# The pooling's small products one by one between other units

## The edit

The four PM units of a span stood in a row in `UNITS`: for span 0 behind the second pair of gate units, for span 1 ahead of the first output projection, for spans 2 and 3 behind the 21st UP unit of spans 0 and 1. Now span 0's stand behind each of the four U units of span 1, span 1's behind the last four branch units of span 0, and those of spans 2 and 3 behind UP units 20 to 23. Nothing else in the file differs; `BANK`, `FREED`, `DONE` and `SLOTS` are worked out from the list.

```diff
 for _p in range(2):
     for _kind in ("T1", "Q", "K", "V", "U"):
-        _add(_kind, _p, 4)
+        if _p and _kind == "U":
+            for _i in range(4):
+                UNITS.append(("U", _p, _i, 0))
+                UNITS.append(("PM", 0, _i, 0))
+        else:
+            _add(_kind, _p, 4)
 for _p in range(NP):
     for _dc in range(9):
         if _dc < 8:
             UNITS.append(("GA", _p, _dc, 0))
             UNITS.append(("GB", _p, _dc, 0))
-        if _p == 0 and _dc == 1:
-            _add("PM", 0, 4)
         if _dc:
             for _k, _kind in enumerate(("BP", "BS")):
                 UNITS.append((_kind, _p, _dc - 1, 0))
+                if _p == 0 and _dc >= 7:
+                    UNITS.append(("PM", 1, 2 * (_dc - 7) + _k, 0))
                 if _dc >= 7 and _p + 2 < NP:
                     UNITS.append(("T1", _p + 2, 2 * (_dc - 7) + _k, 0))
-    if _p == 0:
-        _add("PM", 1, 4)
     for _t in range(4):
         _add("O", _p, 2, _t)
...
     for _f in range(32):
         UNITS.append(("UP", _p, _f, 0))
-        if _f == 20 and _p + 2 < NP:
-            _add("PM", _p + 2, 4)
+        if 20 <= _f < 24 and _p + 2 < NP:
+            UNITS.append(("PM", _p + 2, _f - 20, 0))
```

## The computation

```python
proj = jnp.einsum('bsd,de->bse', h, w_in)           # u_pool | q | k | v
...
win_sum = csg[:, hi] - csg[:, lo]                   # windows 2, 4, 8, 16
pooled = win_sum / count - uf[:, :, c0:c1]
outs.append(jnp.einsum('bsc,cd->bsd', pooled.astype(u.dtype), w_pool_mix[g]))
...
y_pool = jnp.einsum('bsc,cd->bsd', multiscale_pool(u_pool, w_pool_mix, pool_scale), w_br_pool)
y_sb = jnp.einsum('bsc,cd->bsd', o_sb, w_br_sb)
merged = gates[..., :D_MODEL] * y_pool + gates[..., D_MODEL:] * y_sb
mix = jnp.einsum('bsd,de->bse', merged, w_out)
...
a = jnp.square(jax.nn.relu(jnp.einsum('bsd,df->bsf', h2, w_up)))
ff = jnp.einsum('bsf,fd->bsd', a, w_down)
```

## Baseline

| what | value |
|---|---|
| three timed runs | 1256.11, 1184.57 and 1263.28 us; median 1256.11 us |
| the profiled execution, time / span of its slowest core | 1184.43 us / 1182.9 us |
| TensorE matmul busy | 1022.1 us, 86% |
| VectorE busy | 684.8 us, 58% |
| ScalarE busy | 587.3 us, 50% |
| GpSimd busy | 404.0 us, 34% |
| chain that ended last, by engine | PE 57%, DVE 16%, DMA 11%, issue 8%, ACT 5% |

### One profiled run, no edit

One profiled execution on the slowest core, in us unless ns is written; L12 is line 12 of the kernel. 1 busy time (PEld: TensorE's weight loads), 2 busy tenths in 40 slices (PEclk: granted clock), 3 DMA queues, 4 the chain that ended last, 5 costly groups with the idle time before them and its releaser, 6 DMA issues.

```text
span 1182.9 us, 20397 instructions; the slowest of 8 cores (1168.8 to 1182.9 us)
## 1 busy us (share of the span) xinstructions
PE 1022.1 (86%) x6352; PEld 479.1 (40%) x6352; DVE 684.8 (58%) x897; ACT 587.3 (50%) x1064; POOL 404.0 (34%) x431
## 2 busy tenths in 40 slices
PE   3787887988898888799989986996999988969996
PEld 1243333443344443344444443443444433434442
DVE  2276586849864465478796556554776563353301
ACT  3464654654554445456656553446665642263211
POOL 0034353233244465333334545550334462200003
PEclk9898998999899998899999998997999998979998
DMA  8904796787574738933665454462221414924441
GB/s 195 248 18 81 155 193 127 248 161 160 126 144 95 172 87 228 268 113 111 193 149 172 107 144 142 151 241 73 108 107 72 144 54 126 301 90 143 143 142 71
DMA packets 29864, 171.65 MB, mean 145 GB/s; under 512 B 4288, under 2 KB 4288, under 8 KB 16192
## 3 DMA queue, kind: packets, MB, share of 16 engines
q1 hardware_dynamic: 23184, 129.32, 32.1%
q0 software_dynamic: 6576, 41.03, 21.5%
HBM read 173.62 MB, written 37.75 MB: 179 GB/s over the span
## 4 chain that ended last, share of the span: by engine, by line
PE 57%; DVE 16%; DMA 11%; issue 8%; ACT 5%; POOL 1%; DVEq 1%; POOLq 0%; ACTq 0%; SPq 0%
PE pd L479 16%; PE pd L484 15%; PE pd L461 7%; DVE RR L720 6%; PE pt L432 4%; PE pd L450 3%; DMA WS<-w_down 3%; PE pd L469 3%; PE pz L406 3%; DMA WS<-w_gb 2%; PE po L419 2%; PE pd L474 2%; DMA WS<-w_in 2%; DMA WS<-wbf 2%; PE pd L453 2%
## 5 line engine op out<-in xcount | busy, mean ns | idle before, releaser
L720 DVE TENSOR_TENSOR_SCAN RR<-pz,RR,MSK 128x512 f32<-128x512 f32 x192 | 235.6, 1269 | 103.8 <-ACT pz L536 102.5
L824 POOL TENSOR_TENSOR AA<-RR 128x1024 bf16<-128x1024 f32 (+3 forms) x160 | 265.9, 1662 | 8.7 <-DVE RR L720 2.6
L479 PE MATMUL pd<-H,WS 128*128 128x512 bf16 x1024 | 238.4, 389 | 11.0 <-DVE ATB L779 5.7
L484 PE MATMUL pd<-WS,ATB 128*128 128x512 bf16 x1024 | 240.6, 390 | 7.8 <-DMA WS<-w_down 7.8
L536 ACT ACTIVATE pz<-pz 128x512 f32<-128x512 f32 (+3 forms) x320 | 151.6, 515 | 130.9 <-PE pz L406 130.9
L479 PEld LDWEIGHTS pd<-H,WS 128*128 128x128 bf16 x1024 | 99.8, 100 | 130.1 <-issue 26.2
L543 ACT ACTIVATE AS<-pt 128x1024 bf16<-128x1024 bf16 (+3 forms) x160 | 144.0, 900 | 16.5 <-PE pt L432 15.8
L484 PEld LDWEIGHTS pd<-WS,ATB 128*128 128x128 bf16 x1024 | 99.8, 100 | 121.4 <-issue 19.1
L779 DVE TENSOR_TENSOR ATB<-pd,HB 128x512 bf16<-128x512 f32 x128 | 87.0, 686 | 100.2 <-ACT HB L601 95.1
L601 ACT ACTIVATE HB<-pd 128x512 f32<-128x512 f32 x128 | 76.5, 598 | 132.9 <-PE pd L479 110.9
L461 PE MATMUL pd<-HT,WS 128*128 128x512 bf16 x512 | 126.2, 401 | 17.4 <-DMA WS<-w_gb 12.6
(11 more groups left out here) (92 smaller groups left out, 943.0 us busy)
## 6 DMA issues: line engine op xcount, KB each, us to landing
WS<-wbf SPq DMA_DIRECT2D x54, 1024.0 KB, 5.9
wbf<-WS SPq DMA_DIRECT2D x22, 1024.0 KB, 10.7
WS<-wbf SPq DMA_DIRECT2D x20, 768.0 KB, 6.1
WS<-w_up POOLq DMA_DIRECT2D x12, 1024.0 KB, 10.5
WS<-w_down POOLq DMA_DIRECT2D x12, 1024.0 KB, 11.0
WS<-w_gb POOLq DMA_DIRECT2D x12, 768.0 KB, 10.9
X<-x SPq DMA_DIRECT2D x16, 512.0 KB, 9.1
out<-X SPq DMA_DIRECT2D x16, 512.0 KB, 9.0
```

What stands on the lines that cost most here:

```text
L479: i = e.matmul(bank(u), wblk(u, 8 * (a % 4) + k), H2[:, k, :], start=k == 0, stop=k == 7)
L484: i = e.matmul(bank(u), AT[:, 8 * (j % 4) + f, a * 128:(a + 1) * 128], wblk(u, 4 * f, 512), start=j % 4 == 0 and f == 0, stop=j % 4 == 3 a ...
L720: e.tensor_tensor_scan(out=r[:, hd, c0 + 1:513], data0=PZ[(2 * n + hd) % 3][:, c0:512], data1=MSK[:, 0:512 - c0], initial=1.0 if t["diag"] ...
L824: e.tensor_tensor(out=AA[n % 3][:, :, c0:512], in0=r[:, :, c0:512], in1=r[:, :, c0 + 1:513], op=ALU.subtract).then_inc(su_d, 1)
```

## A guess before measuring

The prediction took TensorE's own order of units as the bound (busy 86% of the span): 8.0 us of its waits, less about 3 us given back, leaves 5 us off 1184.4 us, so 1179 us, range 1171 to 1187 us.

## Measured

Faster: a run takes 0.71% less time than it did.

| | before | after |
|---|---|---|
| median of the timed runs | 1184.84 us | 1176.78 us |
| ratio to before, 95% interval | 1 | 0.9929 [0.9903, 0.9955] |
| profiled execution / its slowest core's span | 1184.43 / 1182.9 us | 1177.9 / 1176.4 us |
| mean of the eight cores' spans, profiled execution | 1176.9 us | 1171.3 us |
| mean granted clock, eight cores | 0.950 | 0.950 |

Runs with one die at a lower clock (one execution of after took 1274.94 us) are left out of all ratios here. The kernel is 8.4 us faster (0.0071 x 1184.84), with an interval from 5.3 to 11.5 us.

What follows compares the result with a forecast made beforehand.

Steps and rivals of the forecast that it cites:

- The main cause: At the 16 pooling products: TensorE waits while three PSUM banks are emptied by slower copies; 6.4 us of waits in all.
- The first row: Span 0's four pooling products: 2.4 us to win, 1.15 us ahead of the fourth product and 1.25 us behind the row.
- The third and fourth rows: Pooling products of spans 2 and 3, among the UP units: waits of 2.5 + 0.7 us for VectorE and ScalarE to go.
- The second row: Span 1's four products, ahead of the first output projection: waits of 1.9 + 0.2 + 0.3 us counted as won.
- The third taken off for waits on weights: At gate, branch and down weight waits (12.6 and 7.8 us): about 3 us of the 8.0 us won is given back.
- The way to the other side: First burst's stage: pool projection's weight slot freed about 1.2 us later, interleaved ScalarE copies delaying attention's sigmoids; about 1189 us.

## Looking back

### Why the prediction came out as it did

The prediction was 1179 us, 5 us faster, from 8.0 us of TensorE's waits at the four rows of pooling products, of which it took off a third. Measured were 1176.78 us, a ratio of 0.9929 [0.9903, 0.9955] or 8.4 us (5.3 to 11.5 us). The direction was right, the sizes of two terms were not: the gain counted for the second row of products, and the third taken off for waits on weights. The forecast gain of 5 us lies just below the measured interval.

The main cause, waits for banks behind products shorter than the emptying of a bank: right. Four products of 0.38 us stood in a row, and each had its bank emptied by a ScalarE copy of 0.69 us; one by one they stand between longer units. The products' waits fell from 6.4 to 0.4 us, and the branch product's wait for the first row's copies, 1.25 us, went. Of the 6.4 us only 2.0 were for the pooling copies; 4.4 were for the banks of the units ahead of the row, which the short products came to too soon. Two runs show that copies in a row cost: with every pooling copy made twice the kernel with rows lost 14.7 us, and the one with single products 2.5 us, which is within the noise; TensorE's waits for these copies grew by 7.6 us in rows and by 2.7 us singly. The Trainium skill, Perfetto Trace Analysis, section Matmuls, says that independent matmul groups should rotate through PSUM banks so that the emptying of one overlaps the next group's matmuls. Both kernels rotate through the same three banks. The traces bear the sentence out where longer groups follow (0.4 us of waits), and show that rotation alone isn't enough where the next ones are shorter than the copy (6.4 us).

The first row: right in size. It was to give 2.4 us (1.15 us ahead of its fourth product, 1.25 us behind). Moved alone it gave 2.8 us (1.5 to 4.1 us). Some of that agreement is luck: eight attention steps moved with it, and in that run the units behind the branch product took 15.5 to 15.8 us on seven cores, at a granted clock of 0.89 to 0.91, where they had taken 14.1 us at 1.00. So about 1.5 us that the forecast did not have was lost there, and about as much must have been won elsewhere; where, the runs don't say.

The third and fourth rows: right. Their waits for VectorE and ScalarE were 2.5 + 0.7 us. Moved alone, these two rows gave 3.4 us (2.1 to 4.9 us), and no attention step moved with them.

The second row: wrong. "Each product should find its bank free" was true of the products, and 1.9 + 0.2 + 0.3 us were counted as won. Moved alone, this row gave nothing: 1.0009 [0.9993, 1.0025]. The waits moved to the products' neighbours. In the changed kernel a transpose waits 1.80 us for the copy of an earlier one, and the output product 0.31 + 1.00 us for VectorE and GpSimd. From the branch product where the row now begins to the attention step behind the first two output units it took 20.2 us before and 19.7 us after, on the mean of the eight cores. What the prediction left out is that the list of units also places the attention's steps. One step came to stand ahead of the third transpose and the last branch unit, so that its ScalarE copy and sigmoids, its 2.46 us of scan and its subtraction went ahead of what TensorE waited for next. With all steps put back in their old places the changed order took 0.9902 [0.9875, 0.9928] of before, and that stretch 16.4 us. The traces of the eight cores show these 3.3 us; that the whole kernel gains them over the change as it stands is likely but not shown, as the two ratios' intervals overlap.

The third taken off for waits on weights: too large. TensorE waited 12.6 us before and 11.5 us after for the gate and branch weights, 7.8 and 9.8 us for the down weights, together 0.9 us more. So about 1 us was given back there, where the prediction took off 3 us. It also put all 12.6 us into the stage of the first burst; 6.6 us of them lay there, which became 6.9 us, and the rest lay in the next span's gates. The errors point opposite ways: some 2.4 us too much for the second row, some 2 us too little for what the rest brings to the end. That the time came so near the forecast is in part owed to this. They don't add up to the 3.4 us between 5 and 8.4 us; the parts measured alone sum to 5.1 us with 2.7 us of uncertainty, and which of them is worth more in company is open.

The way to the other side, about 1189 us by a weight slot that is free later and copies that hold up the sigmoids: the first half did not show, as the wait for the gate and branch weights changed from 6.6 to 6.9 us in the stage of the first burst and fell by 1.1 us in all. The second half named the right engine, ScalarE, and the wrong direction: among the last branch units it was a step's work that held up a transpose's copy, and it cost part of the gain and not all of it.

### What to carry to other kernels

Products that are shorter than the emptying of their bank belong one by one between long units; in a row they ran at the pace of the emptying here, though three banks rotated. Ask of the neighbours at the new place, too: which engine works for them there, and what else does the new order move? An order that is worked out from costs moves other work along with what was meant, and here one attention step in a new place took back about what one row of products was to give.

### What the runs showed of the hardware

Waits can cost more than their length, where the clock falls behind them. With the copies made twice in the rows, TensorE waited 1.93 and 3.60 us, and in the 17.0 us behind them the granted clock was 0.83, a share at the lower of the two levels (1.2 and 2.4 GHz); behind 1.15 and 1.25 us in the kernel before it was 1.00, and the same units took 14.1 us. By an estimate from clocks and spans, up to 7.6 us of the 14.7 us came that way. Over the whole execution the change left the clock where it was, 0.950 before and after, but not in this stretch: in the changed kernel it was 0.90 there, and the units took 15.6 us, though nothing waited for a copy. Ahead of it TensorE had waited 1.78 us for VectorE, as it had in the kernel before, where the clock stayed at 1.00. So what brings the clock down at this place is open. The Trainium skill, TensorE: Matmul & The Clock Gate, section "A second HAM failure mode: psum-queue depth-cycling", tells of short idle stretches between groups of matmuls that make the clock swing between its two levels. The run with the copies twice agrees, 0.83 against 1.00; the kernel before, with shorter waits, shows none in that stretch, and the changed kernel, without those waits, shows 0.90.
